# Expert weights in halves of 1792 columns with the contraction outermost, and the hidden activations turned on VectorE

**Profile.** One profiled execution on the slowest core, in us unless ns is written; L12 is line 12 of the kernel. 1 busy time (PEld: TensorE's weight loads), 2 busy tenths in 40 slices (PEclk: granted clock), 3 DMA queues, 4 the chain that ended last, 5 costly groups with the idle time before them and its releaser, 6 DMA issues.

```text
span 1643.0 us, 42174 instructions
## 1 busy us (share of the span) xinstructions
PE 1557.4 (95%) x19760; PEld 999.4 (61%) x19761; DVE 290.4 (18%) x753; ACT 222.7 (14%) x594; POOL 110.8 (7%) x183
## 2 busy tenths in 40 slices
PE   4999899999999998999999999999999999999895
PEld 1876458777778764755555565555555555555552
DVE  0256410000033662310100100100101001001013
ACT  1221421000021123200100100100101001001001
POOL 5031203000001120010000000000000000001000
PEclk7999999999999998999999999999999999999998
DMA  9548936444434576499999999999999999999990
GB/s 334 183 162 311 404 103 191 154 154 154 151 118 143 207 287 227 165 388 394 385 395 392 381 386 391 382 386 390 385 386 386 385 386 383 390 387 392 388 349 28
DMA packets 213951, 491.17 MB, mean 299 GB/s; under 512 B 9287, under 2 KB 55015, under 8 KB 207623
## 3 DMA queue, kind: packets, MB, share of 16 engines
q1 hardware_dynamic: 206876, 469.32, 77.7%
q0 software_dynamic: 6896, 19.11, 3.3%
HBM read 478.13 MB, written 10.26 MB: 297 GB/s over the span
## 4 chain that ended last, share of the span: by engine, by line
PE 76%; DMA 15%; DVE 5%; ACT 2%; issue 1%; SPq 0%; POOL 0%; DVEq 0%; POOLq 0%
PE ps L1281 28%; DMA arena<-in_moe_w_up 13%; PE ps L1301 13%; PE ps L1135 8%; PE ps L797 7%; PE ps L1143 4%; PE ps L1101 4%; PE ps L745 2%; DMA arena<-in_w_mod 1%; PE ps L1288 1%; PE ps L779 1%; PE ps L1115 1%; PE ps L1123 1%; DVE o_scratch L1735 1%; PE ps L844 1%
## 5 line engine op out<-in xcount | busy, mean ns | idle before, releaser
L1281 PE MATMUL ps<-arena,scratch 128*32 128x256 f32 x10752 | 605.9, 380 | 16.5 <-DMA arena<-in_moe_w_up 14.0
L1281 PEld LDWEIGHTS ps<-arena,scratch 128*32 128x32 f32 x10752 | 353.5, 110 | 243.1 <-issue 35.0
L1301 PE MATMUL ps<-arena,scratch 128*32 128x256 f32 x5376 | 300.5, 379 | 4.5 <-ACT scratch L1404 4.5
L1301 PEld LDWEIGHTS ps<-arena,scratch 128*32 128x32 f32 x5376 | 173.9, 110 | 120.4 <-ACT scratch L1404 6.4
L2041 DVE TENSOR_TENSOR scratch<-scratch,ps 128x128 f32<-128x128 f32 x168 | 48.3, 288 | 806.8 <-ACT scratch L1604 806.8
L797 PE MATMUL ps<-arena,hT 128*128 128x256 f32 (+1 forms) x704 | 153.5, 376 | 0.0
L1604 ACT ACTIVATE scratch<-ps 128x128 f32<-128x128 f32 x168 | 46.5, 277 | 786.3 <-PE ps L1281 786.3
L797 PEld LDWEIGHTS ps<-arena,hT 128*128 128x128 f32 x704 | 130.6, 190 | 17.8 <-issue 1.1
L1135 PE MATMUL ps<-hT,arena 128*128 128x256 f32 x640 | 141.1, 379 | 0.0
L1135 PEld LDWEIGHTS ps<-hT,arena 128*128 128x128 f32 x640 | 121.6, 190 | 24.2 <-issue 8.6
L745 PE MATMUL ps<-arena,cond 128*32 128x512 f32 x384 | 56.1, 688 | 9.5 <-DMA arena<-in_w_mod 9.5
(11 more groups left out here) (378 smaller groups left out, 880.2 us busy)
## 6 DMA issues: line engine op xcount, KB each, us to landing
arena<-in_moe_w_gate SPq DMA_DIRECT2D x112, 1024.0 KB, 12.1
arena<-in_moe_w_up SPq DMA_DIRECT2D x112, 1024.0 KB, 14.1
arena<-in_moe_w_down SPq DMA_DIRECT2D x112, 1024.0 KB, 14.4
arena<-in_w_mod SPq DMA_DIRECT2D x48, 1024.0 KB, 6.9
arena<-in_w_in SPq DMA_DIRECT2D x20, 1024.0 KB, 6.8
arena<-in_ffn_w_gate SPq DMA_DIRECT2D x11, 1024.0 KB, 5.7
arena<-in_ffn_w_up SPq DMA_DIRECT2D x11, 1024.0 KB, 8.2
arena<-in_ffn_w_down SPq DMA_DIRECT2D x11, 1024.0 KB
```

The costliest lines, as they stand in the source:

```text
L1281: ins = mm(ps[32 * g:32 * g + 32, 4 + i % 3, 0:256], e_h[:, kt, 32 * t:32 * t + 32], gate_up_pair(u, kt, g), start=(kt == 0), stop=(kt == ...
L1301: ins = mm(y_part(q, t), e_hidT[:, g, 32 * t:32 * t + 32], arena[:, at + QUARTER * q:at + QUARTER * q + QUARTER], start=(first and t % 2 = ...
```

**Starting point.**

| | us |
|---|---|
| time, median of 3 runs | 1650.2 |
| lowest and highest | 1645.36, 1650.46 |
| span of the profiled execution | 1643.0 |
| TensorE matmuls busy | 1557.4 (95%) |
| TensorE weight loads busy (they overlap) | 999.4 (61%) |
| VectorE busy | 290.4 (18%) |
| ScalarE busy | 222.7 (14%) |

**Reference program.**

```python
def moe_swiglu(h, router, wg, wu, wd):
    logits = (h @ router).astype(jnp.float32)
    top_v, top_i = lax.top_k(logits, TOP_K)          # TOP_K = 2
    w = jax.nn.softmax(top_v, axis=-1)
    gate = jnp.sum(jax.nn.one_hot(top_i, N_EXPERTS, dtype=jnp.float32) * w[..., None], axis=-2)
    y = jnp.zeros_like(h)
    for e in range(N_EXPERTS):                        # 8 experts
        y = y + gate[..., e:e + 1] * swiglu(h, wg[e], wu[e], wd[e])
    return y
# swiglu(h, wg, wu, wd) = (silu(h @ wg) * (h @ wu)) @ wd
# wg[e], wu[e]: 1024 x 3584 float32; wd[e]: 3584 x 1024 float32
```

**Patch.** An expert is now two halves of 1792 hidden columns. A page is 128 rows of 1792 numbers (7,168 bytes a row): one contraction step of gate or of up, or a seventh of a half's down weights. There are 18 slots. The contraction step is outermost: the six PSUM banks of three tiles (gate and up apart) stay open over all eight steps, and a page comes free as soon as the third tile has used it. A matmul has 448 moving columns. The down matmuls of half n-1 follow the gate/up matmuls of half n. The hidden activations are turned in 32x32 blocks by VectorE, with hidden columns dealt out so that the blocks are what the down matmuls need; TensorE's turns and ScalarE's copies of them are gone. The last scatter is done from four row groups, and its result is added to x from PSUM. To make room, small parameters move into the arena that the slots reuse. Cut to its core:

```diff
+MOE_ORDER = (5, 8, 9, 10, 11, 12, 13, 14, 15, 16, 6, 7, 0, 1, 2, 3, 4, 17)
+MOE_SLOTS = len(MOE_ORDER)
...
+    HW = D_FFE // 2
+    GW = HW // 4
+    CHUNKS = HW // P
+    N_HALVES = 2 * E
+    DOWN_PAGES = CHUNKS * D // HW
...
+    blocks = [("gu", 0)]
+    for n in range(1, N_HALVES):
+        blocks += [("gu", n), ("down", n - 1)]
+    blocks.append(("down", N_HALVES - 1))
+    moe_pages, moe_used_at = [], {}
+    for stage, n in blocks:
+        if stage == "gu":
+            keys = [(kind, n, kt) for kt in range(KT) for kind in ("gate", "up")]
+            counted = keys[:-2]
+        else:
+            keys = [("down", n, j) for j in range(DOWN_PAGES)]
+            counted = keys[:-1]
+        moe_pages += keys
+        for key in counted:
+            moe_used_at[key] = len(moe_used_at) + 1
...
+            def load_moe_page(m):
+                kind, n, j = moe_pages[m]
+                e, half = n // 2, slice(HW * (n % 2), HW * (n % 2) + HW)
+                if kind == "down":
+                    rows = io["moe_w_down"][0][e, half, :].rearrange("(p r) n -> p (r n)", p=P)
+                    src = rows[:, HW * j:HW * j + HW]
                 else:
-                    w, half = (gate_v, up_v)[k % 2], slice(KT // 2 * (k // 2), KT // 2 * (k // 2 + 1))
-                    dst, src = KT // 2, w[bass.ds(e, 1), :, half, 512 * u:512 * u + 512].rearrange("e p k n -> p (e k) n")
-                sp.dma_start(arena[:, at:at + PAGE].rearrange("p (b n) -> p b n", b=dst), src)\
-                    .then_inc(loaded[moe_slot[j % MOE_SLOTS]], 16)
-
-            def wait_expert_page_used(e, j):
-
-                u = j // 6
-                if j % 6 >= 4:
-                    sp.wait_ge(down_done, e * UNITS + (DENSE_BLOCKS - 1 + u + 1))
+                    src = io["moe_w_gate" if kind == "gate" else "moe_w_up"][0][e, P * j:P * j + P, half]
+                sp.dma_start(moe_slot(moe_pages[m]), src).then_inc(moe_loaded[m % MOE_SLOTS], 16)
+
+            def wait_moe_page_used(m):
+
+                kind, n, j = moe_pages[m]
+                if moe_pages[m] in moe_used_at:
+                    sp.wait_ge(moe_used, moe_used_at[moe_pages[m]])
+                elif kind == "down":
+                    sp.wait_ge(down_done, DENSE_BLOCKS - 1 + n + 1)
                 else:
-                    sp.wait_ge(gu_done, e * MOE_TILES + (DENSE_BLOCKS + TILES * (u + 1)))
...
+            for m in range(MOE_SLOTS, len(moe_pages)):
+                wait_moe_page_used(m - MOE_SLOTS)
+                load_moe_page(m)
...
             def gather_turn(e):
 
                 pe.wait_ge(rows_in, 16 * e)
+                pe.wait_ge(hid_ready, DENSE_BLOCKS + TILES * (2 * e - 1) + 1)
                 for kt in range(KT):
-                    ins = turn(ps[:, 2 + kt // 4, P * (kt % 4):P * (kt % 4) + CAP], e_rows[:, P * kt:P * kt + P],
+                    ins = turn(ps[:, kt // 4, P * (kt % 4):P * (kt % 4) + CAP], e_rows[:, P * kt:P * kt + P],
                                ident[0:CAP, 0:CAP])
                 ins.then_inc(gather_done, 1)
 
+            def turn_sel_w():
+
+                pe.wait_ge(sel_w_ready, 1)
+                pe.wait_ge(hid_ready, DENSE_BLOCKS + TILES * (N_HALVES - 1) + 1)
+                for s in range(NS):
+                    for t in range(TILES):
+                        k = TILES * s + t
+                        ins = turn(ps[:, k // 4, P * (k % 4):P * (k % 4) + P], sel_w[:, s, t, :], ident)
+                ins.then_inc(sel_w_turned, 1)
+
             def scatter(s):
 
-                for half in range(2):
-                    ins = mm(ps[:, 2 + 2 * s + half, :], sel_wT[:, s, :], e_y[:, HALF * half:HALF * half + HALF],
-                             start=True, stop=True)
+                for t in range(TILES):
+                    for q in range(4):
+                        ins = mm(ps[:, SCATTER_BANKS[s][q], 0:QUARTER], sel_wT[32 * q:32 * q + 32, TILES * s + t, :],
+                                 e_y[32 * q:32 * q + 32, t, :], start=(t == 0), stop=(t == TILES - 1),
+                                 tile_position=(32 * q, 0))
                 ins.then_inc(scatter_done, 1)
...
+                def tile_step(n, t, kt):
+
+                    for w, kind in enumerate(("gate", "up")):
+                        if t == 0:
+                            wait_moe_page(pe, (kind, n, kt))
                         for g in range(4):
-                            ins = mm(ps[32 * g:32 * g + 32, 4 + i % 3, 0:256], e_h[:, kt, 32 * t:32 * t + 32],
-                                     gate_up_pair(u, kt, g), start=(kt == 0), stop=(kt == KT - 1))
-                    ins.then_inc(gu_done, steps_of(t, tiles))
-
-                def turn_hidden(e, u, tiles):
-                    pe.wait_ge(hid_ready, e * MOE_TILES + (DENSE_BLOCKS + TILES * (u + 1)))
-                    for t in range(tiles):
-                        ins = turn(ps[:, 7, P * t:P * t + P], e_hid[:, u % 2, t, :], ident)
-                    ins.then_inc(hid_turned, 1)
-
-                def unit_down(e, u, tiles):
-
-                    pe.wait_ge(hidT_ready, e * UNITS + (u + 1))
-                    wait_expert_page(e, 6 * u + 4)
-                    wait_expert_page(e, 6 * u + 5)
-                    for g in range(4):
-                        at = moe_at[(6 * u + 4 + g // 2) % MOE_SLOTS] + D * (g % 2)
-                        first, final = u == 0 and g == 0, u == UNITS - 1 and g == 3
-                        for t in range(tiles):
+                            ins = mm(ps[32 * g:32 * g + 32, 2 * t + w, 0:GW], e_h[:, kt, 32 * t:32 * t + 32],
+                                     moe_slot((kind, n, kt))[:, GW * g:GW * g + GW], start=(kt == 0), stop=(kt == KT - 1))
+                        if t == TILES - 1 and kt < KT - 1:
+                            ins.then_inc(moe_used, 1)
+                    if kt == KT - 1:
+                        ins.then_inc(gu_done, 1)
...
+                def gate_up_half(n):
+
+                    if n % 2 == 0:
+                        pe.wait_ge(gathered_act, n // 2 + 1)
+                        pe.wait_ge(gathered_dve, n // 2 + 1)
+                    for kt in range(KT - 2):
+                        for t in range(TILES):
+                            if kt == 0 and n:
+                                pe.wait_ge(hid_ready, DENSE_BLOCKS + TILES * (n - 1) + t + 1)
+                            tile_step(n, t, kt)
+                    for t in range(TILES):
+                        for kt in range(KT - 2, KT):
+                            tile_step(n, t, kt)
...
+                def down_half(n):
+
+                    e, last_half = n // 2, n % 2 == 1
+                    pe.wait_ge(hidT_ready, TILES * (n + 1))
+                    if not last_half:
+                        pe.wait_ge(y_copied_act, e + 1)
+                        pe.wait_ge(y_copied_dve, e + 1)
+                    per_page = HW // QUARTER
+                    for r in range(CHUNKS):
+                        for j in range(DOWN_PAGES):
+                            if 4 * r <= per_page * j < 4 * r + 4:
+                                wait_moe_page(pe, ("down", n, j))
+                        for t in range(TILES):
                             for q in range(4):
-                                ins = mm(y_part(q, t), e_hidT[:, g, 32 * t:32 * t + 32],
-                                         arena[:, at + QUARTER * q:at + QUARTER * q + QUARTER],
-                                         start=(first and t % 2 == 0), stop=(final and t in (1, 2)),
-                                         skip_group_check=True)
+                                j, i = divmod(4 * r + q, per_page)
+                                ins = mm(y_part(q, t), e_hidT[n % 2][:, t, 32 * r:32 * r + 32],
+                                         moe_slot(("down", n, j))[:, QUARTER * i:QUARTER * i + QUARTER],
+                                         start=(not last_half and r == 0 and t % 2 == 0),
+                                         stop=(last_half and r == CHUNKS - 1 and t in (1, 2)), skip_group_check=True)
+                                if t == TILES - 1 and i == per_page - 1 and j < DOWN_PAGES - 1:
+                                    ins.then_inc(moe_used, 1)
+                        if r == CHUNKS // 2 and not last_half:
+                            if e + 1 < E:
+                                gather_turn(e + 1)
+                            else:
+                                turn_sel_w()
                     ins.then_inc(down_done, 1)
...
-                    for u in range(UNITS):
-                        for j in range(4):
-                            wait_expert_page(e, 6 * u + j)
-                        tile_gate_up(e, u, 0, tiles)
-                        if u:
-                            turn_hidden(e, u - 1, tiles)
-                        else:
-                            pe.wait_ge(y_copied_act, e + 1)
-                            pe.wait_ge(y_copied_dve, e + 1)
```

(183 more changed lines are left out.)

237 lines of the change are left out of this document (78 added, 159 removed).

**Forecast.** TensorE was taken to bound the experts at about 877 us, weights just fast enough: 61 us less than 938, about 3 us off the tail, a few us back to waits, giving 1588 us, between 1570 and 1622.

**Effect.** The kernel now needs 3.7% less time.

The changed kernel takes 1588.28 us (median of 4 runs, 1587.69 to 1588.67), against 1650.33 us for the kernel before in the same series: a ratio of 0.9627, with a 95% interval of 0.9608 to 0.9647. The span of the profiled execution goes from 1643.0 to 1585.5 us.

What follows compares the result with a forecast made beforehand.

Steps and rivals of the forecast that it cites:

- TensorE's floor: In the experts: matmuls keep 871 us, plus 6 us of turned rows, so TensorE needs at least 877 us.
- 27 us of turns, all of them on the chain: In the experts: the change removes 56 x 0.48 = 27 us of TensorE's turns, all on the chain.
- The weights just fast enough: In the experts: 335.8 MB of weights take 870 us at 386 GB/s, against TensorE's 877 us.
- the other case: Weights of the experts at the 409 GB/s that pages of 8 KB rows reached: 821 us for 335.8 MB.
- The rival that the new rows would lower the rate to some 345 GB/s: Experts' weights: rows far apart in memory, 335.8 MB take 973 us, kernel about 1685 us; chance of slower 0.04.
- The tail: After the last down matmul: 21.6 us lose about 3 us, from fewer output copies and additions.
- the few us of waits that were added for the first half: In the experts' first half: pages come late, so a few us go back to waits.

**Why the prediction was right on the time and wrong on some of its reasons.**

The forecast was 1588 us, between 1570 and 1622; the kernel takes 1588.28.

**The main cause.** The arrival of the weights was the limit of the experts, TensorE's own work lay 21 us below it, and the change eases both: longer rows raise the rate of the weights from 386 to some 413 GB/s, and TensorE loses its turns of the hidden activations. In the kernel before, moving the turns alone to VectorE changed the experts by 0.3 us (937.9 to 937.6 us), reading rows of 8 KB alone by 21.0 us (to 916.9 us), and both together by 47.5 us (to 890.4 us). Whole runs gave 4.3, 24.3 and 49.0 us less than the 1650.95 us that the kernel before took beside them, the last from a single run. In the changed kernel, putting back rows of 1,792 bytes for gate and up alone gave 40.5 of its 62.7 us back (875.2 to 915.7 us, 1632.07 us in all). The kernels with 8 KB rows put other weights than the reference's into the pages of gate and up, and the changed kernel with short rows pairs hidden columns that do not belong together; the bytes and the matmuls are as many.

**TensorE's floor: right.** The forecast kept the matmuls' 871 us, since the same columns stream through, took away 56 turns of 0.48 us, added 6 us for turning the next expert's rows, and came to 877 us. The changed kernel takes 875.2 us, without an idle moment. Fewer and longer matmuls saved next to nothing: gate and up of a half take 36.08 us, and the same columns took 3.5 units of 10.37 us, 36.3 us, before. VectorE's turns, 953 ns each, lie wholly behind the other half's matmuls, as forecast.

**"27 us of turns, all of them on the chain": this step failed.** As a part of TensorE's own work the 27 us were right; as a saving of the kernel before they were not. The profile page of the kernel before gives the shares of the span that each line has in the chain that ended last; L1281 are the gate/up matmuls, L1301 the down matmuls and L1288 the turns:

```profile
PE ps L1281 28%; DMA arena<-in_moe_w_up 13%; PE ps L1301 13%; PE ps L1135 8%; PE ps L797 7%; PE ps L1143 4%; PE ps L1101 4%; PE ps L745 2%; DMA arena<-in_w_mod 1%; PE ps L1288 1%; PE ps L779 1%; PE ps L1115 1%; PE ps L1123 1%; DVE o_scratch L1735 1%; PE ps L844 1%
```

Transfers of weights had 13% of the span, and the turns 1%: followed through the experts, the chain holds 37 of the 56 groups of turns, 17.8 us, and 220 us of transfers. With the turns gone and all else kept, TensorE's waits for weights grew from 14.0 to 41.3 us, by 27.3 us, as much as the turns had taken. An engine's work is worth its time only down to the next limit, and a DMA share of 1.03 in the window that the forecast took its 386 GB/s from pointed to that limit.

**"The weights just fast enough" at 386 GB/s: this step failed too.** The forecast divided 335.8 MB by 386 GB/s and got 870 us, just under TensorE's 877. With gate and up in short rows, at 384 to 385 GB/s, the changed kernel needed 915.7 us: 27.9 us of waits for weights, and 887.2 us of TensorE's busy time in place of 875.1. The budget left out 11.23 MB of the experts' rows and of instructions that pass through the same engines: 347.06 MB at 386 GB/s are 899 us, 22 us beyond TensorE's floor, before any work that is left when the last page lands. The forecast held because the longer rows moved 412 to 414 GB/s. It had named 409 GB/s for them as the other case, from a window (175 to 185 us) in which another queue moved 3.37 of the 4.09 MB; the 416 GB/s from 145 to 150 us, where the queue that loads pages of 8 KB rows moved 2.06 of the 2.08 MB, would have shown it. The changed kernel with gate and up in short rows took 1632.07 us, 44 us above the forecast and outside its range. The rival that the new rows would lower the rate to some 345 GB/s, a figure that no row of the profile gave, did not come.

The Trainium skill (DMA: Bandwidth & Descriptors, "Specifications") puts the smallest transfer for line rate at 512 bytes; these runs differ from it, since with two thirds of the bytes in rows of 1,792 or 2,048 bytes the full engines moved 384 to 386 GB/s, and with all in rows of 7,168 bytes 412 to 414.

**The tail: wrong sign, hidden in the sum.** The forecast took 3 us off the 21.6 us behind the last down matmul. They became 24.3 us. The change puts TensorE's branch over the code for crowded experts between the last output copy and the scatters. 4.35 us pass there, with an instruction load in the trace, and after that idle time the scatters run at a granted clock of 0.50, the lower level of 1.2 GHz: 5.19 us up to the first addition that waits for them. With the scatters ahead of the branch the two were 0.04 and 1.62 us, the second at a granted clock of 1.00; the stretch took 16.5 us, and the kernel 1579.05 us. The Trainium skill (Runtime: NRT & Kernel Launch, "Instruction fetch mechanics") states that a taken branch whose target isn't in the window fetched ahead stalls for a fetch; the runs agree, with 4.35 us against 0.04, but the branch also reads the count that decides it, and no run parts the reading from the jump.

**How much of the match is luck.** That 1588 meets 1588.28 so closely is luck in part. The experts became 62.7 us shorter, where 61 were forecast; the end came out 5.7 us longer than forecast; the few us of waits that were added for the first half did not come, as TensorE never waited for weights there. The stages of the kernel before were also read in an execution with a span of 1643.0 us, at the low end of its runs, and taken off the median of 1650: between the two profiled executions the span fell by 57.5 us, and between the medians the time fell by 62.

**What stays open.** The changed kernel's experts are 15.2 us shorter than those of the kernel before with both turns and rows mended. Of that, 7.8 us are waits that the trace names (4.3 us for weights, 3.5 us for the last turn of an expert). The rest is TensorE's busy time, 882.3 against 875.1 us; how 18 slots, pages freed one step at a time, longer matmuls and the order of halves share it was not tried one by one. Nor do the runs show why longer rows move faster. The stages rest on one profiled execution of each kernel.

**What to carry to other kernels.**

When the DMA share is at 1 and an engine still waits for what DMA brings, work taken off that engine can come back as waits: find the rate of the transfers, count all the bytes that share it, and look for transfers in the chain before summing savings from it. Where two limits stand close, ease both in one change, and test each alone before believing either; here the parts gave 0.3 and 21.0 us and the whole 47.5. A branch over code that is not run, between two dependent steps at the end, cost 7.8 us here: put it behind the last work.

**What the runs showed of the hardware that was not expected.**

- The length of a row that DMA reads still mattered at 2 KB: in windows from 1000 to 1400 us 384 to 386 GB/s with two thirds of the bytes in rows of 1,792 or 2,048 bytes, against 412 to 414 GB/s with all in rows of 7,168, at a DMA share of 1.02 to 1.04 in each.
- A transfer of 896 KB whose outermost dimension was 4 in place of 128 left the DMA engines busy for 0.58 to 0.62 of the time in two windows of 200 us, at 203 to 210 GB/s; the kernel took 1.53 times as long as the one before.
- One branch over code that was not entered, with the reading of its count, held TensorE's next matmul back by 4.35 us and was followed by a granted clock of 0.50; moving the scatters ahead of it shortened the end by 7.8 us.
